# Gated delta rule on compact 64-token chunks in quarters of the TensorE array, with the output projection begun between the chunks

## What was changed

Each pair of heads with the same position in their 128-row tile (the code's `par`, 0 or 1) now shares one 128 x 512 tile: eight chunk matrices of 64 x 64 for each half of the partitions. All products of the solve become matmuls of 64 x 64 x 64, in turns in the upper left and the lower right quarter of the array. The decay matrices come from TensorE: row sums of masked gates, minus the column term, plus a large negative number above the diagonal, so that one exponential gives the masked decay; VectorE's subtractions, the copies of gates on GpSimd and its masks of A and QK are gone. In the chunk loop the product with w adds onto u in PSUM, each engine has fewer and larger operations, and TensorE runs parts of the output projection (first the inputs from pooling and attention, `Y2_ORDER`) between the steps. Norm and gate are done in two halves of 256 tokens; the first lies inside the chunk loop. The output projection goes by half column blocks (`OUT2_SUBS`), and three weight halves rather than two are split ahead of attention. The core of the diff, with removed blocks of more than four lines left out, as the lines of the kernel above have them:

```diff
+Y2_ORDER = (6, 7, 0, 1, 2, 3, 4, 5)
+OUT2_SUBS = ((0, 0), (0, 1), (1, 0), (2, 0), (1, 1), (2, 1), (3, 0), (3, 1))
...
-    t["strict"] = same64 * (row < col) * 1.0
     t["later"] = same64 * (row > col) * 1.0
+    r64, c64 = row % CHUNK, np.arange(CHUNK)[None, :]
+    t["incl2"] = 1.0 * (r64 <= c64)
+    t["neg_incl2"] = -1.0 * (r64 <= c64)
+    t["not_later2"] = np.where(r64 > c64, -BIG, 0.0)
+    t["eye2"] = 1.0 * (r64 == c64)
     for lv in range(6):
         s = 2 ** lv
-        t[f"level{lv}"] = 1.0 * (((col // s) % 2 == 1) & (row // s == col // s - 1))
+        t[f"level{lv}"] = 1.0 * (((c64 // s) % 2 == 1) & (r64 // s == c64 // s - 1))
...
-            if hd >= 4:
-                decay_scores_tensor(e, hd - 4)
-            if 3 <= hd < 7:
-                decay_spread_tensor(e, hd - 3)
+            if hd == 3:
+                gate_rows_tensor(e, "beta", BI, tuple(decay_vector.at(("kb", f)) for f in range(2)))
+            if hd == 4:
+                gate_rows_tensor(e, "decay", GI, tuple(decay_exp.at(("e", f)) for f in range(2)))
+                decay_tensor(e)
+            if hd in (5, 6):
+                decay_scores_tensor(e, "aq"[hd - 5])
...
+    def gate_rows_tensor(e, key, tiles, until):
+        e.wait_ge(*gate_rows.at((key, 1)))
+        for p in range(2):
+            claim(e, 3 + p, *until)
+        for p in range(2):
+            for par in range(2):
+                m = e.matmul(psum[rows_of(par), 3 + p, :], K("ones")[rows_of(p), 0:HEAD], tile2(tiles[par])[rows_of(p), :], True,
+                             True)
+        m.then_inc(*gate_row_sum.inc(key))
+    def decay_tensor(e):
+        g4 = g_c.rearrange("p (t f q) -> p q f t", t=NT, f=2)
+        for par, bank in enumerate(DECAY_BANKS):
+            claim(e, bank, decay_exp.at(("d", par)))
+            out = psum[:, bank, :].rearrange("p (f t n) -> p f t n", f=2, t=NT)
+            for p in range(2):
+                e.matmul(psum[rows_of(p), bank, :], K("ones")[rows_of(p), 0:HEAD], tile2(GI[par])[rows_of(p), :], True, False)
+            for f in range(2):
+                for p in range(2):
+                    e.matmul(out[rows_of(p), f], K2("neg_incl2")[rows_of(p), :],
+                             g4[rows_of(p), par, f].unsqueeze(2).to_broadcast([CHUNK, NT, CHUNK]), False, False)
+            for p in range(2):
+                m = e.matmul(psum[rows_of(p), bank, :].rearrange("p (c n) -> p c n", n=CHUNK),
+                             K("ident")[rows_of(p), p * CHUNK:(p + 1) * CHUNK],
+                             K2("not_later2")[rows_of(p), :].unsqueeze(1).to_broadcast([CHUNK, 2 * NT, CHUNK]), False, True)
+            m.then_inc(*gate_row_sum.inc(("d", par)))
+    def decay_scores_tensor(e, key):
+        for par in range(2):
+            claim(e, 3 + par, decay_vector.at((key, par)))
+        for f in range(2):
+            e.wait_ge(*gdn_unit.at(f))
+            e.wait_ge(*gdn_unit.at(2 + f))
+            e.wait_ge(*decay_vector.at(("kb", f)))
+        for f in range(2):
             for t in range(NT):
...
+                for par, p in ((0, 0), (1, 1), (0, 1), (1, 0)):
+                    rows, sl, c = rows_of(par), slice(t * P + p * CHUNK, t * P + (p + 1) * CHUNK), (f * NT + t) * CHUNK
+                    m = e.matmul(psum[rows_of(p), 3 + par, c:c + CHUNK], qkv_T(2 + f)[rows, sl],
+                                 (tile2(KB[f]) if key == "a" else qkv_T(f))[rows, sl], True, True)
+        m.then_inc(*gdn_scored.inc(key))
...
-    KB, EB, AT, QKT, TT, UU, XX, BT = (8, 9), (10, 11), 0, 4, 12, 16, 32, 36
+    GI, BI, KB, EB, DT, AT, QKT = (0, 1), (2, 3), (8, 9), (10, 11), (4, 12), (5, 13), (6, 14)
+    TT, UU, XX, BT = (0, 1), (2, 3), (4, 12), ((7, 15), (8, 9))
+    DECAY_BANKS = (5, 7)
...
+    def by_half(bank, f):
+        return psum[:, bank:bank + 2, :].rearrange("p q (f t n) -> p f t q n", f=2, t=NT)[:, f]
+    def by_token(tile):
+        return tile.rearrange("p (t q n) -> p t q n", t=NT, q=2)
+    def key_beta_vector(e):
+        e.wait_ge(*gate_row_sum.at("beta"))
+        e.wait_ge(*mla_scored.at((1, 3)))
+        for f in range(2):
+            e.wait_ge(*gdn_unit.at(2 + f))
+            e.tensor_tensor(by_token(tile2(KB[f])), by_token(qkv_T(2 + f)), by_half(3, f), ALU.mult).then_inc(
+                *decay_vector.inc(("kb", f)))
+    def decay_scores_vector(e, key):
+        e.wait_ge(*gdn_scored.at(key))
+        e.wait_ge(*mla_scored.at(({"a": 5, "q": 6}[key], 3)))
+        for par in range(2):
+            e.wait_ge(*decay_exp.at(("d", par)))
+            e.tensor_tensor(tile2((AT if key == "a" else QKT)[par]), psum[:, 3 + par, :], tile2(DT[par]), ALU.mult).then_inc(
...
+            if hd == 4:
+                e.wait_ge(*gate_row_sum.at("decay"))
+                e.wait_ge(*mla_scored.at((3, 3)))
+                for f in range(2):
+                    e.activation(by_token(tile2(EB[f])), by_half(3, f), ACT.Exp).then_inc(*decay_exp.inc(("e", f)))
+                e.wait_ge(*mla_scored.at((4, 3)))
+                for par, bank in enumerate(DECAY_BANKS):
+                    e.wait_ge(*gate_row_sum.at(("d", par)))
+                    e.activation(tile2(DT[par]), psum[:, bank, :], ACT.Exp).then_inc(*decay_exp.inc(("d", par)))
...
+        for key, tiles, name, col in (("decay", GI, "incl2", g_c), ("beta", BI, "eye2", beta_c)):
+            if key == "beta":
+                e.wait_ge(*gate_vector.at("beta"))
+            for par in range(2):
+                e.wait_ge(*mla_scored.at((tiles[par], 3)))
+                e.tensor_tensor(tile2(tiles[par]).rearrange("p (f t n) -> p f t n", f=2, t=NT),
+                                K2(name).unsqueeze(1).unsqueeze(1).to_broadcast([P, 2, NT, CHUNK]),
+                                col.rearrange("p (t f q) -> p q f t", t=NT, f=2)[:, par].unsqueeze(3).to_broadcast(
+                                    [P, 2, NT, CHUNK]), ALU.mult).then_inc(*gate_rows.inc((key, par)))
...
+    def each_chunk():
+        for f in range(2):
+            for t in range(NT):
+                for p in range(2):
+                    yield rows_of(p), chunk_cols(f, t)
+    def out2_half(e, s, k0, k1, n0=0, n1=2):
+        j, part = OUT2_SUBS[s]
+        s += OUT2_SUB0
+        for k in range(k0, k1):
+            y = Y2_ORDER[4 * part + k]
+            for n in range(n0, n1):
+                c = slice(k * CW + n * P, k * CW + n * P + P)
+                if part == 0 and k == 0:
+                    claim(e, RES_BANKS[j][n], gate_applied.at((0, 2 * j + n)))
+                m = three(e, psum[:, RES_BANKS[j][n], :], w_hi[:, s % NSUB, c], w_lo[:, s % NSUB, c], h_hi[:, y, :], h_lo[:, y, :],
+                          part == 0 and k == 0, part == 1 and k == 3, (w_hi_ready.at(s), *y2_hi(y)),
+                          (w_lo_ready.at(s), *y2_lo(y)))
+                if k == 3:
+                    m.then_inc(*products.inc(*[(("out2", j), n)] * part, *[("sub", s)] * n))
+    OUT2_SUB0 = len(SUBS) - len(OUT2_SUBS)
...
+            for par in range(2):
+                B_, T_ = tile2(BT[lv % 2][par]), tile2(TT[par])
+                claim(e, par, level_x.at((lv, par)) if lv else t_done.at((0, par)))
+                e.wait_ge(*level_masked.at((lv, par)))
+                if lv:
+                    e.wait_ge(*t_done.at((lv - 1, par)))
+                for r, c in each_chunk():
+                    m = e.matmul(psum[r, par, c], B_[r, c], T_[r, c] if lv else K2("eye2")[r, :], True, True)
+                m.then_inc(*level_product.inc((lv, par)))
+            for par in range(2 if lv else 0):
+                X_, U_ = tile2(XX[par]), tile2(UU[par])
+                e.wait_ge(*level_x.at((lv, par)))
+                e.wait_ge(*u_done.at((lv - 1, par)))
+                if lv < 5:
+                    claim(e, 2 + par, t_done.at((lv, par)))
+                    for r, c in each_chunk():
+                        m = e.matmul(psum[r, 2 + par, c], U_[r, c], X_[r, c], True, True)
+                    m.then_inc(*level_product.inc(("t", lv, par)))
+                claim(e, 4 + par, u_done.at((lv, par)))
+                for r, c in each_chunk():
+                    m = e.matmul(psum[r, 4 + par, c], X_[r, c], U_[r, c], True, True)
+                m.then_inc(*level_product.inc(("u", lv, par)))
+        for p in range(2):
+            claim(e, 2 + p, w_copied.at(1))
+        e.wait_ge(*rows_scaled.at("kbg"))
+        for par in range(2):
+            e.wait_ge(*u_done.at((5, par)))
+        for f in range(2):
+            for t in range(NT):
+                for par, p in ((0, 0), (1, 1), (1, 0), (0, 1)):
+                    c = (4 * t + 2 * f + par) * HEAD
+                    m = e.matmul(psum[rows_of(par), 2 + p, chunk_cols(f, t)], kbg[rows_of(p), c:c + HEAD],
+                                 tile2(UU[par])[rows_of(p), chunk_cols(f, t)], True, True)
+        m.then_inc(*u_product.inc("w"))
+        e.wait_ge(*rows_scaled.at("vb"))
+        for par in range(2):
```

(188 more changed lines are left out.)

331 lines of the change are left out of this document (69 added, 262 removed).

## The computation

```python
def gated_delta_rule(q, k, v, g, beta):          # chunks of 64 tokens, 8 of them
    gc = cumsum(g); decay = where(incl, exp(gc_i - gc_j), 0); kb = k * beta
    a_mat = where(strict, kb k^T * decay, 0)
    u, w = triangular_solve(I + a_mat, [v * beta, kb * exp(gc)])
    qk = where(incl, q k^T * decay, 0)
    def step(state, inp):                        # one chunk after the other
        v_new = u_i - w_i state
        o_i = (q_i exp(gc)) state + qk_i v_new
        state = state * exp(gc_last) + (k_i exp(gc_last - gc))^T v_new
        return state, o_i
    ...
y_gdn = rms_norm(o, out_g) * silu(z)
y = concat(y_mla, y_gdn, y_pool) @ w_out         # then residual and layer norm
```

## The kernel as it stood

| what | before |
|---|---|
| median of the timed runs | 2944.22 us |
| time of the profiled execution | 2947.59 us |
| span of the profiled execution | 2945.8 us |
| mean granted TensorE clock | 0.952 |
| TensorE busy | 2692.2 us (91%) |
| VectorE busy | 1264.8 us (43%) |
| ScalarE busy | 859.4 us (29%) |
| GpSimd busy | 464.2 us (16%) |
| TensorE's share of the chain that ended last | 86% |

### One profiled run, no edit

How to read it: one execution, slowest core, us unless ns; L and a number is a source line. 1 busy time by engine, 2 the same in 40 slices (tenths; PEclk the granted TensorE clock), 3 DMA queues, 4 the chain that set the end, 5 groups by cost and what they waited for, 6 DMA issues and landing times.

```text
span 2945.8 us, 28467 instructions
## 1 busy us (share of the span) xinstructions
PE 2692.2 (91%) x11790; PEld 1987.5 (67%) x11790; DVE 1264.8 (43%) x1825; ACT 859.4 (29%) x1202; POOL 464.2 (16%) x373
## 2 busy tenths in 40 slices
PE   8999999999999999999999999999796576877774
PEld 6888887668888888888876688888652365532222
DVE  4333356435534355343564355343325744431114
ACT  4222331453322333223314533222323412310001
POOL 2202220013202232022100132021200131000001
PEclk9999999999999999999999999999897887979996
DMA  4232252002433233332320024332210000359992
GB/s 152 93 107 88 84 197 72 29 15 100 165 110 126 82 122 147 122 128 72 115 72 29 15 100 165 110 127 86 102 54 29 1 1 1 157 194 422 422 418 101
DMA packets 56214, 348.38 MB, mean 118 GB/s; under 512 B 6258, under 2 KB 6258, under 8 KB 19602
## 3 DMA queue, kind: packets, MB, share of 16 engines
q1 hardware_dynamic: 48690, 317.59, 28.6%
q0 software_dynamic: 4944, 20.54, 1.9%
q10 hardware_dynamic: 2448, 8.39, 0.7%
HBM read 329.72 MB, written 16.78 MB: 118 GB/s over the span
## 4 chain that ended last, share of the span: by engine, by line
PE 86%; DVE 5%; ACT 3%; issue 3%; DMA 2%; POOL 1%; POOLq 0%; SPq 0%; DVEq 0%; ACTq 0%
PE psum L195 85%; ACT mixer_arena L214 1%; DMA expert_ring<-moe_in 1%; PE psum L198 1%; DVE mixer_arena L225 1%; DVE mixer_arena L222 1%; DVE x L225 1%; POOL square_sum L217 0%; DVE mixer_arena L217 0%; DVE square_sum L225 0%; ACT mixer_arena L213 0%; DVE small L234 0%; ACT h_hi L214 0%; ACT L202 0%; DVE w_lo L217 0%
## 5 line engine op out<-in xcount | busy, mean ns | idle before, releaser
L195 PE MATMUL psum<-h_hi,w_hi 128*128 128x512 f32 x1904 | 751.2, 395 | 10.5 <-ACT h_hi L214 9.5
L195 PE MATMUL psum<-h_lo,w_hi 128*128 128x512 f32 x1904 | 744.3, 391 | 2.6 <-POOL h_lo L217 1.5
L217 DVE TENSOR_TENSOR w_lo<-ring,w_hi 128x1024 fp32r<-128x1024 f32 x358 | 459.5, 1293 | 666.1 <-ACT w_hi L214 663.6
L195 PE MATMUL psum<-h_hi,w_lo 128*128 128x512 f32 x1904 | 743.3, 390 | 0.0
L214 ACT ACTIVATE w_hi<-ring 128x1024 fp32r<-128x1024 f32 x358 | 370.7, 1039 | 787.8 <-PE psum L195 734.9
L195 PEld LDWEIGHTS psum<-h_hi,w_hi 128*128 128x128 f32 x1904 | 359.0, 189 | 92.3 <-issue 16.5
L195 PEld LDWEIGHTS psum<-h_lo,w_hi 128*128 128x128 f32 x1904 | 358.9, 189 | 84.5 <-issue 4.5
L195 PEld LDWEIGHTS psum<-h_hi,w_lo 128*128 128x128 f32 x1904 | 358.6, 188 | 74.7
L195 PE MATMUL psum<-mixer_arena 128*128 128x128 f32 (+13 forms) x1344 | 274.7, 370 | 56.2 <-DVE mixer_arena L231 21.0
L195 PE MATMUL psum<-hidden_hi,w_hi 128*128 128x512 f32 x704 | 273.9, 389 | 0.0
L195 PE MATMUL psum<-hidden_lo,w_hi 128*128 128x512 f32 x704 | 273.9, 389 | 0.0
(11 more groups left out here) (198 smaller groups left out, 2199.7 us busy)
## 6 DMA issues: line engine op xcount, KB each, us to landing
ring<-ffn_in SPq DMA_DIRECT2D x88, 1024.0 KB, 5.5
expert_ring<-moe_in SPq DMA_DIRECT2D x64, 1024.0 KB, 23.9
ring<-ffn_out SPq DMA_DIRECT2D x32, 1024.0 KB, 4.9
expert_ring<-moe_down SPq DMA_DIRECT2D x32, 1024.0 KB, 25.4
ring<-w_mod SPq DMA_DIRECT2D x24, 1024.0 KB, 4.8
ring<-mix_w_in SPq DMA_DIRECT2D x20, 1024.0 KB, 4.9
ring<-ffn_out SPq DMA_DIRECT2D x16, 512.0 KB, 3.8
ring<-mix_w_out SPq DMA_DIRECT2D x8, 1024.0 KB, 4.8
```

What stands on the lines that cost most here:

```text
L195: return self.e.matmul(out, lhsT, rhs, start=start, stop=stop, skip_group_check=loose) if self.e else UNBUILT
L217: return self.e.tensor_tensor(out, a, b, op) if self.e else UNBUILT
```

## A guess before measuring

The prediction took the second block's mixer as one serial piece of 175 us with TensorE on its chain. Savings of 25 (solve), 8 (decay, masks) and 23 (norm, projection) sum to 56 us: 2944 - 56 = 2888 us, range 2865 to 2915.

## On the chip

Faster: a run takes 2.6% less time than it did.

The changed kernel takes 2865.51 us (median of 4 runs, 2860.88 to 2869.20) against 2941.48 us before (median of 4, one run more than the three given above, 2938.07 to 2947.45): a ratio of 0.9739, with a 95% interval of 0.9714 to 0.9764. It is 76 us faster. 56 us had been forecast.

A forecast was written before the change was run, and what follows sets the result against it.

The forecast's parts named there:

- the price of a record in the solve: Solve: 0.05 us a record at full clock with neighbours in different quarters, about 55 us for the solve, 25 us less.
- The level of 10 us: Solve: one new level of 96 quarter matmuls, 192 records, takes 10 us; before, about 14.7 us for four heads.
- norm and projection: Behind the chunk loop: both windows' 62.4 us become 156 x 0.232 = 36 us plus about 3, 23 us less.
- The products of u and w: Products of u and w in the second block's mixer: stay even.
- Decay factors and masks: During attention and ahead of the solve: VectorE loses some 10 us of work, GpSimd's last two masks 2.5; 8 us less.
- The wide float32 sums that the prediction feared: Decay and masks: TensorE gets wide float32 sums, counted against the saving; no size of their own, 8 us less in all.
- Overlap of the projection with loop and norm: Chunk loop even at 25 us, six chunks carrying six projection matmuls each; 36 more run while the second half is normed.
- The way to a slower kernel: Solve: no quarter overlap, half clock, 0.122 us a record, solve about 120 us, kernel 2953 us; slower given 0.02.
- What follows: Router and experts behind the mixer: start earlier by the same amount; weights loaded ahead should not hold it.

## Afterwards

### Why the prediction was right in its direction and wrong in its size

The change made the kernel 76 us faster (2941.48 to 2865.51 us); 56 us were forecast, 2888 us with a range from 2865 to 2915. The measured median lies at the lower edge of that range.

**The main cause.** The triangular solve of the gated delta rule fell from 79.8 to 34.4 us, and it began 3.5 us sooner after attention, as GpSimd's last masks were gone: 48.9 us of the 86.8 by which the two traced executions differ. It does as much multiplication in columns as before (192 records of 64 columns a level, 96 of 128 before; a float32 matmul leaves two records). TensorE's busy time in it fell from 63.6 to 31.8 us, its idle time from 16.2 to 2.7 us. What carries this:
- Two quarters of the array work at the same time; this is the largest part. A quarter takes a record of 64 columns every 0.058 us and the full array took one of 128 columns every 0.112 us, so a small matmul is no cheaper by its columns. But in the changed kernel the records start in pairs, one in each quarter, and a record costs 0.030 us. With the same matmuls ordered so that neighbours shared a quarter it cost 0.048 us (three of each 16 still ran beside the other quarter), the solve took 49.8 us and the kernel 2879.44 us: 15.3 us more in the solve. With no record beside another its some 980 records would take 57 us (an estimate, 980 x 0.058). The Trainium skill, page "TensorE: Matmul & The Clock Gate", section "Part 3: Packing small matmuls — row/col tiling", says that small matmuls at different tile positions run together in one array; the traces agree, 0.030 against 0.048 us.
- TensorE no longer waits for ScalarE's copy of the result X. Before, it waited 20 times, 15.3 us in all, once for each head and level. Two heads now share a tile, which halves the number of waits: with one pair of heads after the other TensorE waited 0.70 us twice a level, was idle for 8.5 us, the solve took 41.8 us and the kernel 2868.06 us, within the noise of the changed one. Issuing the other pair's product in between hides the copy and saves 7.3 us of the solve in the traces.
- The full clock is kept; this is a condition and no gain, as the solve had 0.97 before and has 0.98 now. With both orders undone TensorE stayed at a granted clock of 0.50 through nearly all of the solve, which took 95.2 us, and the kernel 2922.66 us. Undone together the orders cost 60.7 us in the solve, where their single costs add to 22.6.

**The step that failed: the price of a record in the solve.** The prediction took 0.05 us, so 10 us a level, 55 us for the solve and 25 us won; it was 0.030 us, 5.8 us and 45.4 us won (48.9 with the masks). The 0.05 came from a row of the old chunk loop, 16 records in 1.32 us, read as 0.083 us each. That row puts two groups together. The chain of waits has the first by itself, and a second began at 2478.27 us:

```profile
2477.65 0.72 PE psum L195 x8
```

The last record of a group lasts 0.31 us, so the eight start within 0.41 us, about 0.05 us a record, and the starts of the single records show them already in pairs, most pairs 0.107 us apart. But the granted clock was 0.50 there. The prediction's 0.05 us, meant for the full clock, is thus the price at half clock; at full clock it is near 0.03. The level of 10 us also has no wait for the copy of X in it, without a reason given; it was right in that, by the order of the products.

**A second step that failed, hidden by others: norm and projection.** 23 us less were forecast, from 62.4 to about 39 us. Measured from the end of the loop to the layer norm's mean it was 62.5 before and 47.3 us after, 15.2 less:

```profile
2427.60:2474.90 47.30, 46.08 (x182) 33.88 (x182) 19.09 (x24) 7.01 (x9) 0.00 (x0) 0.96 0.59 244
```

The forecast had 3 us beside the 156 projection matmuls of 0.232 us. The trace has there 12 records of the layer norm's mean, 0.43 us each, between the projection's matmuls, 3.9 us from the last of these to the mean, and 3.5 us of half clock. Nor did the old projection begin only behind the norm stage: 28 of its 192 matmuls ran inside the 17.8 us given for norm and gate, from 2505.30 us on, so the norm lay open for 9.3 us.

```profile
2505.30 1.41 PE L195 MATMUL psum<-h_hi,w_hi 128*128 128x512 f32 x1
```

The products of u and w, taken as even, gave 3.3 us of this back (6.7 to 3.4 us, two quarters and four at the same time), and the chunk loop 1.8 (25.8 to 24.0 us). That the whole stretch came out near the forecast, 20.2 against 23 us, is luck.

**Decay factors and masks**: 8 us forecast, 12.7 measured (9.2 in attention, 3.5 for the masks behind it). The windows of attention, before and after:

```profile
2237.37:2380.16 142.79, 94.81 (x356) 55.47 (x356) 90.16 (x209) 54.41 (x126) 12.98 (x15) 0.75 0.02 6
```

```profile
2232.12:2365.76 133.64, 86.08 (x406) 45.52 (x408) 84.80 (x187) 50.97 (x121) 9.77 (x8) 0.73 0.01 3
```

VectorE is busy 5.4 us less, not 10: about 4 us came back where GpSimd's new products ran beside it. The wide float32 sums that the prediction feared cost little, since the four quarters of a sum run at the same time: TensorE is busy 8.7 us less in attention. Which of the removed operations gave the 9.2 us was not tried singly.

**Overlap of the projection with loop and norm.** The loop took 24.0 us, near the 25 forecast, and the reason given for it, that what the shorter chain saves goes to the projection's matmuls, is what the trace shows. With no projection matmul ahead of the whole normed output the kernel took 2872.00 us and the stretch from the products of u and w to the mean 85.1 us, 10.4 more; part of that is the clock, 0.84 in this stretch against 0.98. The 9.9 us that stay won against the kernel before are the loop with fewer operations (25.8 to 20.3 us), the products of u and w (6.7 to 3.5 us) and 1.2 us of norm and projection. With the projection only moved out of the loop, right behind it, the kernel took 2868.11 us and the stretch 79.6 us, 4.9 more: the loop then ran at a granted clock of 0.60, as in the kernel before (0.56), and at 1.00 with the projection in it.

**The way to a slower kernel** that the prediction named, no overlap of quarters and half clock through the solve, did not come about in the changed kernel. The kernel with both orders undone came near it, with 0.090 us a record and 95.2 us, where 0.122 and 120 us had been put.

**What follows** (router and experts) started earlier by all that was won and held none of it back: it took 384.1 us against 387.3, a difference that kernels with the same code there show among themselves.

### What to carry to other kernels

Put independent 64 x 64 products so that neighbours lie in different quarters of the array, and issue the work of a second tile between a product and the one that needs its evacuated result; judge both together, as only the trace's granted clock tells whether TensorE stays at full speed. To price a small matmul from a group in the timeline, first see whether the row is one group, take off the latency of its last record, and scale by the granted clock of just that stretch. Work that is put into the gaps of a serial loop may save nothing by its own count and still pay: here the loop kept the full clock with it and lost it without. Before a stage is priced by its window, look which other work already runs in that window.

### What the runs showed of the hardware

**A quarter keeps its pace beside others.** At a granted clock of 1.0 a quarter takes a record of 64 columns every 0.058 us, alone or beside one other (the solve), and beside three (the product with w, 0.015 us a record). At 0.50 it is 0.107 us (the solve with both orders undone). The same with wide matmuls, all at 1.0: timeline of the changed kernel, four float32 sums of 512 columns, one in each quarter, and two in the two diagonal quarters:

```profile
2302.43 1.09 PE L201 MATMUL psum<-mixer_arena,common_tables 64*64 64x512 f32 x8
...
2318.01 1.04 PE L201 MATMUL psum<-mixer_tables,common_tables 64*64 64x512 f32 x4
```

Four matmuls, eight records, are done in 1.09 us, and two in 1.04. The square sum of 512 columns over the full array, two records, takes 1.12 us in the same kernel:

```profile
2422.09 1.12 PE L201 MATMUL psum<-mixer_arena,common_tables 128*128 128x512 f32 x2
```

The Trainium skill, page "TensorEngine Tiling (Array Packing)", section "Theoretical Speedup", has up to two times for a dimension of at most 64; these rows agree, with four matmuls of 64 x 64 in the time of one of 128 x 128.

**The clock falls under a TensorE that looks busy.** In the solve with neighbours in one quarter and waits of 0.69 us the granted clock stayed at 0.50 over 87.7 us in which TensorE was busy for 80.6. With neighbours in one quarter and no waits (48.93 of 49.8 us busy) it was 0.99, and with two quarters at once and waits of 0.70 us (33.27 of 41.8 us busy) 0.98. So neither the busy share nor the waits alone tell the clock.

**VectorE stands beside a busy GpSimd.** In the solve a pair of operations with both tiles in SBUF took 5.53 us, and 1.28 us when it was moved to where GpSimd had nothing left. In attention, four operations from SBUF to SBUF that take 1.27 us in other heads took 5.34 us beside GpSimd:

```profile
2338.02 5.09 POOL L223 TENSOR_TENSOR mixer_arena<-mixer_arena,mixer_tables 128x512 f32<-128x512 f32 x4 [77.89 <-DVE mixer_arena L223]
2338.06 5.34 DVE L228 TENSOR_SCALAR mixer_arena<-mixer_arena,small 128x128 f32<-128x128 f32 x4
```

VectorE's subtractions with one operand in PSUM kept their 0.69 us in the solve while GpSimd was busy (at 2379.84, 2380.77 and 2381.71 us, for one). The Trainium skill, page "SBUF — State Buffer", section "SBUF: two separate sides", calls the port pair that VectorE and GpSimd share "an exclusive lock, not a bandwidth split"; these rows agree, in that VectorE's operation ended only after the last of GpSimd's in both places (2388.2 against 2387.6 us, 2343.4 against 2343.1).
